# Projection weights loaded as float32 by SyncE's queue and cast on three engines, in an encoder layer on eight cores

**Profile.** How to read it: one execution, slowest core, us unless ns; L and a number is a source line. 1 busy time by engine, 2 the same in 40 slices (tenths; PEclk the granted TensorE clock), 3 DMA queues, 4 the chain that set the end, 5 groups by cost and what they waited for, 6 DMA issues and landing times.

```text
span 2421.6 us, 44712 instructions; the slowest of 8 cores (2410.9 to 2421.6 us)
## 1 busy us (share of the span) xinstructions
PE 2164.4 (89%) x16405; PEld 1150.2 (47%) x16405; DVE 1042.5 (43%) x2018; ACT 1191.2 (49%) x2212; POOL 195.6 (8%) x277
## 2 busy tenths in 40 slices
PE   0999999997789888888888778999999999999998
PEld 0555555554445455555555443444444444444444
DVE  0555555555665544434352225333333333333332
ACT  0566666664467777777668762232223232323222
POOL 1122222222000011111100000000000000000000
PEclk9999999997889989999889888999999999999999
DMA  9322222224321344335419453111120202020201
GB/s 161 95 98 89 88 88 88 89 78 105 93 86 55 81 95 65 62 69 79 81 32 179 93 119 96 62 44 62 44 87 18 88 26 96 10 96 20 81 18 53
DMA packets 101921, 185.68 MB, mean 77 GB/s; under 512 B 42625, under 2 KB 63442, under 8 KB 99282
## 3 DMA queue, kind: packets, MB, share of 16 engines
q1 hardware_dynamic: 62882, 140.84, 17.8%
q0 software_dynamic: 38832, 41.98, 12.2%
HBM read 164.28 MB, written 60.49 MB: 93 GB/s over the span
## 4 chain that ended last, share of the span: by engine, by line
PE 80%; DVE 10%; DMA 4%; ACT 3%; issue 3%; another core or an unknown queue 0%; SPq 0%; DVEq 0%; POOL 0%; ACTq 0%; POOLq 0%
PE ps L876 19%; PE ps L863 18%; PE ps L640 15%; PE ps L843 9%; PE ps L894 5%; PE ps L759 5%; DMA s_gs_in<-gsub 2%; ACT s_PT L915 1%; DMA s_oc<-gsc 1%; DVE s_accS L1354 1%; DVE s_yt L1272 1%; PE ps L749 1%; DVE s_accS L1376 1%; PE ps L631 1%; DVE s_bnst L1271 1%
## 5 line engine op out<-in xcount | busy, mean ns | idle before, releaser
L915 ACT ACTIVATE s_PT<-ps,s_k_btab 128x1024 bf16<-128x1024 f32 (+1 forms) x544 | 575.5, 1088 | 183.0 <-PE ps L894 140.4
L863 PE MATMUL ps<-s_fT,s_Wup 128*128 128x512 bf16 (+1 forms) x2304 | 456.7, 360 | 17.1 <-DVE s_fT L1406 12.7
L876 PE MATMUL ps<-s_Wdn,s_upT 128*128 128x512 bf16 (+1 forms) x2112 | 460.9, 379 | 0.0
L843 PE MATMUL ps<-s_KV,s_PT 128*128 128x130 bf16 x4224 | 363.5, 233 | 57.6 <-DVE s_accS L1354 57.5
L640 PE MATMUL ps<-s_Win,s_hT 128*128 128x512 bf16 (+1 forms) x1584 | 377.2, 382 | 0.0
L843 PEld LDWEIGHTS ps<-s_KV,s_PT 128*128 128x128 bf16 x4224 | 268.8, 103 | 177.7 <-issue 174.3
L863 PEld LDWEIGHTS ps<-s_fT,s_Wup 128*128 128x128 bf16 x2304 | 209.0, 98 | 260.6 <-issue 22.5
L876 PEld LDWEIGHTS ps<-s_Wdn,s_upT 128*128 128x128 bf16 (+1 forms) x2112 | 206.5, 98 | 243.0
L1067 ACT ACTIVATE s_rst<-ps 128x512 f32<-128x512 f32 (+1 forms) x288 | 158.7, 556 | 310.2 <-PE ps L863 304.8
L1418 DVE TENSOR_TENSOR s_upT<-s_rst 128x512 bf16<-128x512 f32 (+1 forms) x288 | 182.9, 640 | 267.2 <-ACT s_rst L1067 267.0
L894 PE MATMUL ps<-s_qT,s_KV 64*128 64x256 bf16 (+1 forms) x2176 | 226.7, 289 | 51.3 <-ACT s_PT L915 47.8
(11 more groups left out here) (183 smaller groups left out, 1983.2 us busy)
## 6 DMA issues: line engine op xcount, KB each, us to landing
s_xin<-xp SPq DMA_DIRECT2D x32, 512.0 KB, 3.7
s_x1r<-x1s SPq DMA_DIRECT2D x32, 512.0 KB, 4.8
s_xres<-x1s SPq DMA_DIRECT2D x32, 512.0 KB, 4.8
yp<-s_yf SPq DMA_DIRECT2D x32, 512.0 KB, 3.0
s_xre<-xp SPq DMA_DIRECT2D x18, 512.0 KB, 5.9
x1s<-s_xre SPq DMA_DIRECT2D x18, 512.0 KB, 2.6
kp<-s_kf SPq DMA_DIRECT2D x32, 256.0 KB, 2.6
vp<-s_vf SPq DMA_DIRECT2D x32, 256.0 KB, 2.1
```

The costliest lines, as they stand in the source:

```text
L843: ins = pe.matmul(bank[6 + qt][:, s * VW:(s + 1) * VW], lhsT=pt[:, s, q0:q0 + 128], rhs=Vat(h, 2 * m + t), start=m == 0 and t == 0 and s == 0,
L863: ins = pe.matmul(bank[b][:, 0:ntk], lhsT=Wup[:, kc, c_ * 128:(c_ + 1) * 128], rhs=fT[gp % 2][:, kc, 0:ntk], start=kc == 0, stop=kc == 7, ...
L876: ins = pe.matmul(bank[b][0:nt, :], lhsT=upT[:, c_, kk * 128:kk * 128 + nt], rhs=Wdn[c_ // 8][:, c_ % 8, n * 512:(n + 1) * 512], start=c_ ...
L915: act.activation(out=PT[n % NPT][:, :, 0:w], in_=ps[:, 2 + 2 * sl:4 + 2 * sl, 0:w], func=AF.Exp, bias=C["btab"][:, bi:bi + 1])._wait_ge(S[ ...
```

**Timings so far.**

| what | value |
|---|---|
| time, median of 3 runs | 2425.02 us (2423.13 to 2425.18) |
| the profiled execution's own time | 2423.51 us |
| its span on the slowest core (core 5) | 2421.6 us |
| spans of the eight cores | 2410.9 to 2421.6 us |
| granted TensorE clock, mean of each core | 0.957 to 0.962 |
| TensorE busy, whole span | 2164.4 us, 89% |
| VectorE, ScalarE, GpSimd busy | 43%, 49%, 8% |
| hardware queue q1, whole span | 140.84 MB, 17.8% of 16 engines' span |
| software queue q0, whole span | 41.98 MB, 12.2% of 16 engines' span |
| first matrix instruction of the span | 62.2 us |

**Task.**

```python
def layer_forward(x, S0, past_k, past_v, ...):
    h = rms(x, g_pre_mix)
    z = h @ w_in                      # 1024 x 3088: the projection weights of this change
    q_g, k_g, v_g, r_g, a_g, q_d, k_d, v_d = jnp.split(z, SPLITS, axis=-1)
    gate = jax.nn.log_sigmoid((a_g @ w_gate_up + b_gate).astype(jnp.float32)) / GLA_TAU
    S_new, o_g = gla_scan(S0, qg, kg, vg, gg)          # gated linear attention, chunks of 64
    o_g = rms(o_g, g_gla_out) * jax.nn.silu(rg)
    o_d = diff_attend(qd, keys, vals, ...)             # softmax(s1) - lam * softmax(s2), times V
    o_d = rms(o_d, g_subln) * (1.0 - lam_init)
    x = x + rms(concat(o_g, o_d) @ w_out, g_post_mix)
    f = rms(x, g_pre_ffn)
    f = jnp.square(jax.nn.relu(f @ w_ff_up)) @ w_ff_down
    return x + rms(f, g_post_ffn), kd, vd, S_new
```

**Modification.** The six groups of projection weights are now loaded by SyncE's queue as float32, without a cast, into staging tiles that lie where the keys and values will be (group 4 where the output weights will be, group 5 again in the place of group 0). When a group has landed, VectorE, ScalarE and GpSimd cast 7, 5 and 4 sixteenths of it into the old place of the weights, and TensorE waits for the three parts (event WL, in front of the first T, V, R, K2, Q2 and V2). SyncE's queue begins with the first tokens and the constants of the first tile, then group 0, the tokens of tile 1, more constants, groups 1 to 4, the states, group 5 once group 0 is cast, and the last constants. GpSimd loads the output weights after the last cast. VectorE and GpSimd wait for all casts before tile 1 writes keys and values.

```diff
@@ timeline
+    for i, kind in enumerate(("T", "V", "R", "K2", "Q2", "V2")):
+        k = [e[0:2] for e in tl].index((kind, 0))
+        tl.insert(k, ("WL", i, 0, True, 0.0))
@@ staging tiles
+    wst = [None] * 6
+    cur[0] = kv0
+    for i in range(4):
+        wst[i] = at("wst%d" % i, [128, 8 * (WGRP[i][1] - WGRP[i][0])], F32)
+    wst[4] = at("wst4", [128, 4096], F32, where=w0)
+    wst[5] = at("wst5", [128, 4096], F32, where=kv0)
@@ pe_prog, A and the projections
                 if o == 0:
-                    pe.wait_ge(S["win%d" % WSEM[kind]], 16)
+                    pe.wait_ge(S["win%d" % WSEM[kind]], 3)
@@ the cast
+    def cast_part(i, e):
+        n = 8 * (WGRP[i][1] - WGRP[i][0])
+        a, z = {"dve": (0, 7), "act": (7, 12), "pool": (12, 16)}[e]
+        a, z = a * n // 16, z * n // 16
+        o = 8 * WGRP[i][0]
+        return Win[:, o + a:o + z], wst[i][:, a:z]
@@ act_prog, dve_prog (tensor_copy) and pool_prog in the same way
+            if kind == "WL":
+                out, in_ = cast_part(o, "act")
+                act.copy(out=out, in_=in_)._wait_ge(S["wl%d" % o], 16).then_inc(S["win%d" % o], 1)
@@ dve_prog and pool_prog, KV of tile 1
+                if o == 1:
+                    for i in range(6):
+                        dve.wait_ge(S["win%d" % i], 3)
@@ pool_prog
-        for i, (g0, g1) in enumerate(WGRP):
-            pool.dma_start(out=Win[:, 8 * g0:8 * g1].rearrange("p (a n) -> p a n", a=2),
-                           in_=win_d[:, 8 * g0:8 * g1].rearrange("p (a n) -> p a n", a=2)).then_inc(S["win%d" % i], 16)
-            if i == 0:
-                pool.memset(agT[0][:, :], 1.0)
...
-        pool.dma_start(out=Wout[:, :, :], in_=wout_d.rearrange("p (k n) -> p k n", k=8)).then_inc(S["wout"], 16)
+        pool.memset(agT[0][:, :], 1.0)
...
+            if kind == "WL":
+                out, in_ = cast_part(o, "pool")
+                pool.wait_ge(S["wl%d" % o], 16)
+                pool.tensor_copy(out, in_).then_inc(S["win%d" % o], 1)
+                if o == 5:
+                    pool.wait_ge(S["win4"], 3)
+                    pool.dma_start(out=Wout[:, :, :], in_=wout_d.rearrange("p (k n) -> p k n", k=8)).then_inc(S["wout"], 16)
@@ sp_prog
+        def load_w(i):
+            g0, g1 = WGRP[i]
+            sp.dma_start(out=wst[i][:, :], in_=win_d[:, 8 * g0:8 * g1]).then_inc(S["wl%d" % i], 16)
+
         load_x(0)
-        for nm in ("gpre", "ident"):
...
         sp.dma_start(out=gu_in[:, :], in_=wgu_d).then_inc(S["gu"], 16)
         sp.dma_start(out=lam_in[:, :], in_=lam_d).then_inc(S["lamin"], 16)
         sp.dma_start(out=gs_in[:, :], in_=gsub_d).then_inc(S["lamin"], 16)
-        for nm in [nm for grp in CONST_GROUPS[2:6] for nm in grp]:
...
+        for nm in [nm for grp in CONST_GROUPS[0:3] for nm in grp]:
+            load_const(nm)
+        load_w(0)
         load_x(1)
+        for nm in CONST_GROUPS[3] + CONST_GROUPS[4]:
+            load_const(nm)
+        for i in range(1, 5):
+            load_w(i)
         for i in range(2):
             sp.dma_start(out=S32s[i][:, :, :], in_=sg[2 * i:2 * i + 2].rearrange("b p r c -> r (b p) c")).then_inc(S["sgl"], 16)
+        sp.wait_ge(S["win0"], 3)
+        load_w(5)
+        for nm in CONST_GROUPS[5]:
+            load_const(nm)
```

More of the change, by code:

```diff
@@ L331 @@
     ["c%d" % i for i in range(len(CONST_GROUPS))]
-    + ["win%d" % k for k in range(6)] + ["wout", "gu", "lamin", "sgl"]
+    + ["win%d" % k for k in range(6)] + ["wl%d" % k for k in range(6)] + ["wout", "gu", "lamin", "sgl"]
     + ["xin0", "xin1", "ss", "ln", "rs", "xn", "L", "Eg", "Eg1", "Sg", "G2", "kb", "qkh", "qkh_d", "SU", "Sb0", "osq",
@@ L628, in pe_prog @@
                 if o == 0:
-                    pe.wait_ge(S["win0"], 16)
+                    pe.wait_ge(S["win0"], 3)
                 for kc in range(8):
@@ L927, in act_prog @@
             st = stat[o % 4]
-            if kind == "XA":
+            if kind == "WL":
+                out, in_ = cast_part(o, "act")
+                act.copy(out=out, in_=in_)._wait_ge(S["wl%d" % o], 16).then_inc(S["win%d" % o], 1)
+            elif kind == "XA":
                 if o >= 2:
@@ L1118, in dve_prog @@
             st = stat[o % 4]
-            if kind == "XB":
+            if kind == "WL":
+                out, in_ = cast_part(o, "dve")
+                dve.tensor_copy(out, in_)._wait_ge(S["wl%d" % o], 16).then_inc(S["win%d" % o], 1)
+            elif kind == "XB":
                 if o == 0:
@@ L1444, in pool_prog @@
     def pool_prog(pool):
-        for i, (g0, g1) in enumerate(WGRP):
-            pool.dma_start(out=Win[:, 8 * g0:8 * g1].rearrange("p (a n) -> p a n", a=2),
-                           in_=win_d[:, 8 * g0:8 * g1].rearrange("p (a n) -> p a n", a=2)).then_inc(S["win%d" % i], 16)
-            if i == 0:
-                pool.memset(agT[0][:, :], 1.0)
[L1450 to L1456, removed]
-        pool.dma_start(out=Wout[:, :, :], in_=wout_d.rearrange("p (k n) -> p k n", k=8)).then_inc(S["wout"], 16)
+        pool.memset(agT[0][:, :], 1.0)
+        pool.memset(agT[1][:, :], 1.0)
+        pool.memset(qz[:, :, :], 0.0)
+        pool.memset(qm[:, :, :, :], 0.0)
+        pool.memset(qTs[:, :, :, :, :], 0.0)
+        pool.memset(Vsn[:, :, 128:129], 1.0)
+        pool.memset(S32[:, :, :], 0.0)
+        pool.memset(Sbf[0][:, :, :], 0.0).then_inc(S["pprep"], 1)
         def load_kv(m):
@@ L1472, in pool_prog @@
                 continue
-            if kind == "RB":
+            if kind == "WL":
+                out, in_ = cast_part(o, "pool")
[4 more added lines that the diff above has]
+                    pool.dma_start(out=Wout[:, :, :], in_=wout_d.rearrange("p (k n) -> p k n", k=8)).then_inc(S["wout"], 16)
+            elif kind == "RB":
                 pool.wait_ge(S["Sg"], o + 1)
@@ L1499, in pool_prog @@
                     if o == 1:
+                        for i in range(6):
+                            pool.wait_ge(S["win%d" % i], 3)
                         pool.wait_ge(S["c%d" % CIDX["vsc"]], CWAIT["vsc"])
@@ L1567, in load_r, with load_const @@
             sp.dma_start(out=xres[0:ntok(t), :], in_=rows(x1s, t)).then_inc(S["xl"], 16)
+        def load_const(nm):
+            dst = {"gpre": gpre, "ggla": ggla}.get(nm)
+            src = {"gpre": gpre_d, "ggla": ggla_d}.get(nm)
+            if dst is None:
+                dst, src = C[nm], cd[nm]
+            sp.dma_start(out=dst[:, :], in_=src).then_inc(S["c%d" % CIDX[nm]], 16)
+        def load_w(i):
+            g0, g1 = WGRP[i]
+            sp.dma_start(out=wst[i][:, :], in_=win_d[:, 8 * g0:8 * g1]).then_inc(S["wl%d" % i], 16)
         load_x(0)
-        for nm in ("gpre", "ident"):
-            t = gpre if nm == "gpre" else C[nm]
-            sp.dma_start(out=t[:, :], in_=gpre_d if nm == "gpre" else cd[nm]).then_inc(S["c%d" % CIDX[nm]], 16)
         sp.dma_start(out=gu_in[:, :], in_=wgu_d).then_inc(S["gu"], 16)
```

**Effect.** New time over old: 0.994, so faster.

The kernel is faster: 2410.30 us (median; before 2424.14 us in the same measurement), a ratio of 0.994 with a 95% interval of 0.9925 to 0.9955. By the ratio that is about 14.5 us of 2424; the fastest executions are 2408.46 and 2423.13 us. The profiled execution's span is 2406.9 us on its slowest core, core 6 (2421.6 us on core 5 before).

What follows compares the result with a forecast made beforehand. Until 62 us the prediction saw TensorE bound by late constants, then, with the change, by group 5's landing at 53 us. V2 ending 21 us earlier, less 2 us for slow TensorE, gave 19 us gained: 2406 us, range 2397 to 2418.

Steps and rivals of the forecast that it cites:

- the constants crawl because they share the engines: Before tile 0: lambda inputs landed 43.85 us after issue, sharing 16 DMA engines with weights; VectorE waited 9.61 us more.
- the limit is bytes read, the same for both queues: Weight loading: the hardware queue moves 15.0 MB at the casting queue's 327 GB/s read, taking 46 to 58 us, likeliest 49.
- The strongest counter-case: Weight loading: bytes written limit at 164 GB/s, 15.0 MB take 92 us, kernel about 2446 us; chance of slower 0.07.
- The landing of the last weight group: Group 5, ahead of V2 of tile 0: 49 us of transfer plus 4 us of issue and landing, there at 53 us.
- Casts and V2: After group 5 lands: casts about 1.5 to 2 us, V2 another 2 to 3.5, ending near 58 us.
- The slow TensorE after V2: After V2 of tile 0: TensorE may still be slow from gaps between weight groups, priced at 2 us.
- the gain at V2 reaches the end: After V2 of tile 0: TensorE's order is unchanged and nearly full, so V2's 21 us should reach the end.
- The sum: Whole kernel: V2 of tile 0 ends 21 us earlier, less 2 us for slow TensorE, 19 us gained.
- the start: Kernel before: V2 of tile 0 ends at 79.2 us, the point from which the gain is counted.

**Why the prediction was right, and which terms were mis-sized.**

**The main cause of the gain** is the order of the transfers in the first 60 us, not the float32 load or the hardware queue. Before, small constants shared the 16 DMA engines with 12.65 MB of weights and with the output weights behind them, and VectorE's program waited for them ahead of tile 0; TensorE's first instruction came at 62 us, when both had passed. With constants first and output weights last, tile 0 goes along with its weights and its last projection ends at 61 us instead of 78. The proof is a kernel that kept the casting queue and took only the order: ratio 0.9941 (0.9927 to 0.9954), against 0.994 (0.9925 to 0.9955) for the whole change. Of that, moving the output weights' load behind the constants alone, one added wait, gave 0.9964, or 8.7 us: the first matrix instruction came 8.9 us earlier.

**What no run tests: the order of VectorE's own program.** The lambda inputs, gsub (the gains of the norm behind the attention) and the mask for which VectorE stood until 60.2 us are not inputs of tile 0. The values made from them are first used at 574.7 us or later, and the tokens, the first norm's gains and the identity, which tile 0's norm and transposition do need, had landed at 5.0, 15.5 and 21.9 us. With these few instructions of VectorE, and the one of ScalarE that waits for them, moved behind tile 0's norm, TensorE could have begun long before 62 us. It would then have been held by later landings: tile 1's tokens came at 67.8 us and its norm was done at 70.8 us, while its transposition, which stands ahead of V2 of tile 0 in TensorE's order, began at 76.8 us. So by an estimate from these rows up to 6 us could be had without moving a transfer.

**That the constants crawl because they share the engines: right, and shown.** The prediction named the lambda inputs; the row is that of gsub behind them (the lambda inputs landed at 32.9 us), and VectorE waits for both. gsub's 64 KB took 43.85 us beside the casting queue and 3.5 us ahead of the weights, where the 512 KB of the first norm's gains no longer stood in front of it either. That the sharing does it is shown by the kernel with the output weights' load moved back: gsub still took 43.97 us beside the weights, and the constants behind it, which came when the casting queue loaded nothing any more, no longer made VectorE wait. The trace before shows how: from 15 to 47.5 us the casting queue got 719 packets and the hardware queue 717, but 5.4 MB against 0.28 MB. The two take turns, and a constant's packet of 1 KB or less waits each time for one of the weights' of 8 KB written, 0.77 us. The Trainium skill, in "DMA: Bandwidth & Descriptors" (Queues, rings and completion order), says that each DMA engine alternates between the queues that have work, a packet at a time; the trace agrees, with 719 packets against 717.

**That the limit is bytes read, the same for both queues: right.** The prediction took 327 GB/s from the casting queue's rows for a hardware queue that writes twice as much. Measured per engine, with all eight cores loading: 20.4 GB/s read by the casting queue before, 19.9 by the hardware queue after, 19.9 by the casting queue in the kernel that took only the order. The strongest counter-case, a limit on bytes written at 164 GB/s that would have made the kernel 2446 us, falls: the hardware queue wrote 319 to 341 GB/s in the stretch from 20 to 50 us. Whether the memory or the DMA engines set this rate no run tells apart.

**The landing of the last weight group: mis-sized by 4 us.** The forecast was 53 us, the trace of the slowest core shows 56.8 (55.5 on average). Its rate was right: 15.0 MB in 49 us is 306 GB/s, and from the first weights' issue at 6.3 us to 56.8 us the trace has 15.48 MB in 50.5 us, 306 GB/s. What was missed is that the sixteen engines do not finish together. The signals of group 5's landing come from 51.1 to 56.8 us, eleven of them by 52.3, their mean 52.7; the engines that are done go on with what stands behind (the tokens of later tiles, the last constants), so that 16.26 MB and not 15.0 had moved by 56.8 us. On the eight cores the last signal comes 4.2 to 6.2 us after the first. In the kernel that took only the order, with the casting queue, it comes 0.8 to 2.0 us after; why the engines drift further apart in the change stays open.

**Casts and V2: right.** The forecast was 1.5 to 2 us and 2 to 3.5 us; GpSimd's part, the last, took 1.89 us, V2 3.43 us.

**The slow TensorE after V2, priced at 2 us: about right.** From V2 to V of tile 1 the average gain shrinks from 17.2 to 15.8 us. With TensorE kept busy up to the landing, V2 fell to 1.89 us and V of tile 1 began 1.7 us earlier, but the measured time (ratio 0.9937, 0.9919 to 0.9955) does not separate that from the change.

**That the gain at V2 reaches the end: right to within 2 us.** 15.8 us at tile 1, 14.5 us at the end. The spans of single cores scatter by more than the difference (gains of 4.8 to 18.9 us from one profiled execution to the other), so where the last 1 to 2 us go stays open.

**The sum.** The forecast of 19 us was too large by 4.5 us. By averages over the cores 2.5 us of this are the landing, 0.7 the casts and V2 together, 0.7 the start (V2 ended at 78.5 us on average before, at the 79.2 us of the forecast on the slowest core), and 1.3 were lost between tile 1 and the end; the slow TensorE cost 0.6 less than its price.

**What to carry to other kernels.**

When TensorE stands idle at the start, look at which transfer's landing ends the chain and at what else the DMA engines carry up to then: small constants issued beside bulk loads come when the bulk is through, so issue them first and put loads that are needed late behind them, before changing how the bulk is loaded. Look, too, at what an engine's own program waits for ahead of the first tile: here VectorE stood until 60.2 us for values that are used at 574.7 us or later. Count the bytes read, whichever queue casts, and leave room behind the sum, since a transfer lands with its slowest engine: here 4.2 to 6.2 us after the first one. Test the order alone before paying for staging tiles and casts: here one added wait gave more than half of the gain.

**What the runs showed of the hardware that was not expected.**

The cast inside the transfer costs nothing for these loads, with all eight cores loading: a DMA engine reads 19.9 to 20.4 GB/s whether it writes as many bytes or half.

Two queues share the engines by packets and not by bytes: 719 packets of one and 717 of the other in 32.5 us, 5.4 MB against 0.28 MB. So a constant of 128 short rows beside a bulk load costs turns, whatever its size.

The landing signals of the last weight group's load lie 4.2 to 6.2 us apart on the hardware queue of the changed kernel, and 0.8 to 2.0 us on the casting queue in the same order.

TensorE's granted clock was 0.59 to 0.75 of 2.4 GHz on average in the stretches from 30 to 60 us, in which it worked in bursts of 3.5 to 4.5 us with gaps of 2.5 to 6.3 us, and the eight multiplications of V2, 512 columns each, took 3.43 us, about 429 ns each: the level of 1.2 GHz (512 columns in 429 ns). With the gap ahead of V2 filled by 110 multiplications of 128 columns the clock stood at 1.00 and the eight took 1.89 us. In the kernel before, the first projections after the long idle start ran at 444 ns each, although the granted clock of that stretch reads 1.00; the record does not show every slow stretch.
